# The last seven weight loads of a decoder layer issued from GpSimd's queue in place of SyncE's

## The chip, the cores and the metric

The kernel runs on all 8 cores of one Trainium2 chip. Each core has its own TensorE (PE), VectorE (DVE), ScalarE (ACT), GpSimd (POOL) and SyncE (SP), and 16 DMA engines that bring data from device memory. The metric is device time in microseconds (us) of the slowest core.

## The reference

One layer of a decoder on 256 tokens of width 1024. Two attentions (a block-sparse one and a latent one) are gated, mixed and normalised into h. Then come the expert stage and the end of the layer, which are what matters here:

```python
q = (ht @ w_q)                      # routing: 8 heads, product keys
...                                 # top 16 of 128 x 128 experts per head
a = jnp.einsum('td,ted->te', xc, u_tab[ec])
w = gc * jax.nn.gelu(a, approximate=False)
peer = jnp.einsum('te,ted->td', w, v_tab[ec])
...
r = DEEPNORM_ALPHA * h + peer
ple = sigmoid(r @ w_ple_gate + b_ple_gate) * (p @ w_ple_proj)
x = layer_norm(r + ple, ln2_g, ln2_b)
```

Each token has its own 128 experts, so the rows of `u_tab` and `v_tab` are gathered by index. The last products need two weights: `w_ple_gate` (1024 x 1024) and `w_ple_proj` (256 x 1024), both float32.

## The kernel before, in words

Each core computes the final output of 32 tokens; keys and values of the attentions are computed by every core for all 256. The 32 tokens stand four times on the 128 partitions, once for each quarter of the 1024 columns (`quartered`, line 352: four matmuls of 32 output partitions for each 128 rows of a weight).

There is no scheduler. Every engine runs its own list of instructions in the order in which it is written, and semaphores tie the lists together.

- **SP** issues every weight load, in the order of need, each behind a wait that tells that its place in SBUF is free (lines 285 to 309). `load` (line 278, its issue on line 282) splits a weight into pieces with a semaphore each: `w_ple_gate` into 8 (one for each 128 rows), `w_ple_proj` into 2, 512 KB a piece. The first three pieces of `w_ple_gate` (`PLE_EARLY`) go out after the attention output (`mix_full`). The other five and the two of `w_ple_proj` wait on line 307 for the semaphore of slot 7, `uv_in[7]`, to reach 64: that is the landing of the u half of the last expert row.
- **POOL** issues the gathers (line 318, called on lines 329 and 337). A row of `uv` in device memory holds u and v of one expert, 8 KB; one gather brings one row to each of the 128 partitions, 1 MB. There are 32 experts per partition and eight slots (`uv0` to `uv7`). Gather g waits until the matmuls of gather g-8 have read its slot (`values_done`). The last two experts (`LATE`) are gathered as halves, first both u, then both v: four gathers of 4 KB rows.
- **DVE** takes the dot product of u with h (line 858), ACT its gelu (line 665), DVE makes a diagonal of the weights (line 850), and PE adds the weighted v rows into a bank (line 546). After the last one DVE forms r (line 865), PE transposes it (line 366), and PE multiplies it with `w_ple_gate` and pT with `w_ple_proj` (line 556 and 558, matmuls recorded on line 361), each piece behind its own semaphore (`arrived`, line 270). DVE joins the two (line 871), and the second layer norm and the store follow.

Of the kernel before, what the change touches and what calls it, by code (L numbers as in the profile page):

```python
# [25 lines left out]
KD = D // P  # L26
# [18 lines left out]
KP = PLE // P  # L45
EXPERTS = NK * NK
GATHERS = PH * TK // Q
SLOTS = 8
LATE = 2
PLE_EARLY = 3  # L50
# [187 lines left out]
def program(nc, io):  # L238
    m = memory(nc)
# [14 lines left out]
    with ExitStack() as ctx:  # L254
        ps = [ctx.enter_context(nc.psum_tensor(f"bank{b}", [P, 512], F32)) for b in range(8)]
        s = {n: ctx.enter_context(nc.semaphore(n)) for n in SIGNALS}
        loaded = {n: [ctx.enter_context(nc.semaphore(f"{n}_piece{i}_in")) for i in range(count)] for n, count in PIECES.items()}
        v_in = [ctx.enter_context(nc.semaphore(f"late_v{i}_in")) for i in range(LATE)]
        uv_in = [ctx.enter_context(nc.semaphore(f"uv_slot{i}_in")) for i in range(SLOTS)]
# [16 lines left out]
        @block.sync  # L276
        def _(sp):
            def load(name, pieces=None):
                steps = m[name].shape[1] // PIECES[name]
                for i in range(PIECES[name]) if pieces is None else pieces:  # L280
                    k = slice(i * steps, (i + 1) * steps)
                    sp.dma_start(m[name][:, k], io[name][:, k]).then_inc(loaded[name][i], 16)  # L282


            for i in range(PIECES["xT"]):
                load("xT", [i])
                load("w_ckv", [i])
            for name in ("rows4", "consts", "w_k", "w_q", "w_cq", "w_v", "w_kv_up", "w_q_up", "w_gate0"):
                load(name)

            sp.wait_ge(s["cq_full"], 1)
            load("w_gate1")
            sp.wait_ge(s["v_full"], 1)
            load("w_br")
            sp.wait_ge(s["gate_full"], 1)
            load("w_out")
            sp.wait_ge(s["gate_full"], 2)
            load("pwq0")
            sp.wait_ge(s["qup_full"], 1)
            sp.wait_ge(s["vm_full"], NT)  # L300
            load("subk")
            sp.wait_ge(s["branch_full"], 2)
            load("pwq1")
            sp.wait_ge(s["mix_full"], 1)
            load("w_ple_gate", range(PLE_EARLY))

            sp.wait_ge(uv_in[(GATHERS - 1) % SLOTS], 16 * (GATHERS // SLOTS))
            load("w_ple_gate", range(PLE_EARLY, KD))
            load("w_ple_proj")

            sp.wait_ge(s["out_ready"], 1)
            sp.dma_start(io["out"], m["y_out"][:]).then_inc(s["out_written"], 16)
            sp.wait_ge(s["out_written"], 16)

        @block.gpsimd
        def _(pool):
            def gather(dst, table, index, arrived):
                pool.indirect_dma_start(out=dst, out_offset=None, in_=table, in_offset=bass.IndirectOffsetOnAxis(ap=index, axis=0)  # L318
                                        ).then_inc(arrived, 16)


            for g in range(GATHERS - LATE):
                if g % TK == 0:
                    pool.wait_ge(s["experts_ready"], g // TK + 1)
                if g >= SLOTS:
                    pool.wait_ge(s["values_done"], g - SLOTS + 1)
                else:
                    pool.wait_ge(s["pq_full"], g // (SLOTS // 2) + 1)
                gather(m[f"uv{g % SLOTS}"][:], io["uv"], m["expert"][:, g:g + 1], uv_in[g % SLOTS])

            halves = io["uv"].rearrange("e (w d) -> (e w) d", w=2)
            pool.wait_ge(s["late_experts_ready"], 1)
            for w in range(2):
                for i in range(LATE):
                    g = GATHERS - LATE + i
                    pool.wait_ge(s["values_done"], g - SLOTS + 1)
                    gather(m[f"uv{g % SLOTS}"][:, w * D:(w + 1) * D], halves, m["half_row"][:, w, i:i + 1],
                           (uv_in[g % SLOTS], v_in[i])[w])

        @block.tensor  # L340
        def _(pe):
# [225 lines left out]
        def _(act):  # L567
# [81 lines left out]
            for e, (pq, turned, _) in enumerate(ROUTE_BANKS):  # L649
                two = slice(2 * e, 2 * e + 2)  # L650
                act.wait_ge(s["pq_full"], e + 1)
                copy(m["pq"][:, two, :].rearrange("p i d -> p (i d)"), ps[pq][:, 0:2 * DKH]).then_inc(s["pq_ready"], 1)
                act.wait_ge(s["pqT_full"], e + 1)
                copy(m["pqT"][:, two, :].rearrange("p i d -> p (i d)"), ps[turned][:, 0:2 * P]).then_inc(s["pqT_ready"], 1)
                act.wait_ge(s["hrep_full"], 2 * e + 2)
                copy(m["h_rep"][:, e * 512:(e + 1) * 512], ps[(2, 7)[e]][:, :]).then_inc(s["hrep_ready"], 1)
# [18 lines left out]
        def _(dve):  # L675
# [102 lines left out]
            def top16(pairs):  # L778

                for src, _, vals, _ in pairs:  # L780
                    dv.done(nc.vector.max(vals[:, 0:8], src))  # L781
                dv.wait(dve)
                for src, rest, vals, idx in pairs:
                    dv.done(nc.vector.match_replace(rest, vals[:, 0:8], src, LOWEST))
                    dv.done(nc.vector.max_index(idx[:, 0:8], vals[:, 0:8], src))
                dv.wait(dve)
                for _, rest, vals, _ in pairs:
                    dv.done(nc.vector.max(vals[:, 8:16], rest))
                dv.wait(dve)
                for _, rest, vals, idx in pairs:  # L790
                    dv.done(nc.vector.max_index(idx[:, 8:16], vals[:, 8:16], rest))
                dv.wait(dve)
# [171 lines left out]
```

## Time and profile before

| what | value |
|---|---|
| time of the runs, median | 251.3 us (251.15, 251.3, 251.53) |
| span of the profiled execution, slowest core (core 5) | 249.9 us |
| spans of its other cores | 247.0 to 249.5 us |
| median of the runs less that span | 1.4 us |
| busy on core 5: PE / DVE / ACT / POOL | 143.2 / 81.9 / 41.0 / 37.5 us |
| bytes moved by DMA on core 5 | 78.87 MB, mean 316 GB/s over the span |

The profile is of one execution; for it the span of each core is on record, and what lies around a span shows only as the difference to the median of the runs. The profile divides the span into the instructions of each engine, tells what ended each wait, and gives the share of time in which the 16 DMA engines had a packet under way.

### The profile page before, as it was taken

What the parts mean: (1) busy time and instruction counts of PE and PEld (TensorE: products, weight loads), DVE (VectorE), ACT (ScalarE), POOL (GpSimd) and SP (SyncE); (2) the same over time, 40 slices, a digit from 0 to 9 for tenths busy, and PEclk for the clock granted to TensorE, in tenths of its full rate; (3) what the DMA queues carried; (4) which work ended last, traced back from release to release, by engine and by line L of the source; (5) the groups of instructions that cost most, each with busy time, mean ns of one, the idle gap of its engine ahead of it and who ended that gap; (6) DMA issues with size and microseconds to landing.
All of it is one profiled execution on the core that took longest, in us unless ns stands there. A gap on an engine that the chain in (4) does not pass through costs nothing.

```text
span 249.9 us, 2998 instructions; the slowest of 8 cores (247.0 to 249.9 us)
## 1 busy us (share of the span) xinstructions
PE 143.2 (57%) x1235; PEld 64.5 (26%) x1235; DVE 81.9 (33%) x246; ACT 41.0 (16%) x109; POOL 37.5 (15%) x38
## 2 busy tenths in 40 slices
PE   0799999999978745655360243233333333436743
PEld 0574448447545312322120000000000000001312
DVE  1003004000311300208439864445444444445003
ACT  2006004203153420120040400000000000003021
POOL 0000000000000000000370083223322425200000
PEclk9998899999999996599855555555555555555685
DMA  5999999999999999999999999999999999997960
GB/s 93 360 353 327 325 350 353 353 341 330 315 321 345 329 338 351 334 337 355 306 351 340 345 342 338 324 338 332 349 337 333 340 342 346 345 313 189 273 206 21
DMA packets 11396, 78.87 MB, mean 316 GB/s; under 512 B 1268, under 2 KB 1396, under 8 KB 4340
## 3 DMA queue, kind: packets, MB, share of 16 engines
q1 hardware_dynamic: 6488, 45.14, 55.2%
q0 software_dynamic: 4896, 33.56, 39.2%
q8 instruction: 9, 0.15, 0.2%
q14 instruction: 3, 0.02, 0.0%
HBM read 78.56 MB, written 0.13 MB: 315 GB/s over the span
## 4 chain that ended last, share of the span: by engine, by line
DMA 48%; PE 34%; DVE 6%; SPq 4%; issue 3%; ACT 2%; POOL 1%; POOLq 0%; DVEq 0%
DMA uv<-uv_dram,expert 21%; DMA pwq<-pwq_dram 13%; PE bank L348 12%; PE bank L361 8%; DMA uv<-uv_dram,half_row 6%; DMA w_ple_proj<-w_ple_proj_dram 5%; PE bank L376 4%; SPq L282 4%; DMA w_ckv<-w_ckv_dram 3%; PE bank L546 2%; PE bank L366 2%; POOL uv L318 1%; PE bank L382 1%; PE bank L429 1%; PE bank L437 1%
## 5 line engine op out<-in xcount | busy, mean ns | idle before, releaser
L546 PE MATMUL bank<-uv,w_diag 128*32 128x256 f32 x256 | 34.6, 634 | 66.3 <-DVE w_diag L850 66.3
L318 POOL DMA_INDIRECT uv<-uv_dram,expert x30 | 32.5, 1084 | 172.1 <-DVE expert L824 121.6
L858 DVE SCALAR_TENSOR_TENSOR uv<-uv,h_rep 128x1024 f32<-128x1024 f32 x32 | 39.2, 1229 | 43.0 <-DMA uv<-uv_dram,expert 42.1
L546 PEld LDWEIGHTS bank<-uv,w_diag 128*32 128x32 f32 x256 | 6.5, 140 | 94.4 <-DVE w_diag L850 94.4
L665 ACT ACTIVATE act_gelu<-act 128x1 f32<-128x1 f32 x32 | 6.5, 203 | 81.8 <-DVE uv L858 81.8
L348 PE MATMUL bank<-w_k,xT 128*128 128x512 f32 x32 | 15.7, 654 | 0.0
L376 PE MATMUL bank<-w_ckv,xT 128*128 128x288 f32 x32 | 10.5, 500 | 8.1 <-DMA w_ckv<-w_ckv_dram 8.1
L361 PE MATMUL bank<-pwq,hT 128*32 128x256 f32 x128 | 9.7, 439 | 8.5 <-DMA pwq<-pwq_dram 8.5
L348 PE MATMUL bank<-w_v,xT 128*128 128x512 f32 x32 | 13.9, 592 | 0.0
L376 PEld LDWEIGHTS bank<-w_ckv,xT 128*128 128x128 f32 x32 | 7.6, 241 | 10.6 <-DMA xT<-xT_dram 8.1
L850 DVE TENSOR_SCALAR w_diag<-consts,act_gelu,gates 128x32 f32<-128x32 f32 x32 | 9.5, 297 | 0.1
L348 PEld LDWEIGHTS bank<-w_k,xT 128*128 128x128 f32 x32 | 6.6, 208 | 9.1 <-issue 9.1
L361 PE MATMUL bank<-w_out,mergedT 128*32 128x256 f32 x64 | 5.1, 447 | 5.6 <-DMA w_out<-w_out_dram 5.1
L348 PEld LDWEIGHTS bank<-w_v,xT 128*128 128x128 f32 x32 | 6.0, 190 | 7.2 <-issue 7.2
L361 PEld LDWEIGHTS bank<-pwq,hT 128*32 128x32 f32 x128 | 3.9, 123 | 14.0 <-DMA pwq<-pwq_dram 10.9
L361 PE MATMUL bank<-w_gate,xT 128*32 128x256 f32 x128 | 7.3, 380 | 0.0
L361 PE MATMUL bank<-w_ple_gate,rT 128*32 128x256 f32 x64 | 5.4, 485 | 3.1 <-DMA w_ple_gate<-w_ple_gate_dram 2.7
L781 DVE MAX8 topv<-bank 128x8 f32<-128x128 f32 x4 | 1.0, 289 | 17.8 <-PE bank L531 17.8
L727 DVE RECIPROCAL small<-small 128x1 f32<-128x1 f32 x1 | 0.2, 164 | 17.1 <-ACT small L618 17.1
L318 POOL DMA_INDIRECT uv<-uv_dram,half_row x4 | 4.8, 1188 | 4.3 <-PE bank L546 3.8
L230 DVE TENSOR_TENSOR rope_tmp<-k,consts 128x128 f32<-128x128 f32 x2 | 0.6, 294 | 13.2 <-ACT k L569 13.1
L361 PEld LDWEIGHTS bank<-w_gate,xT 128*32 128x32 f32 x128 | 4.1, 110 | 2.7 <-issue 0.2
(203 smaller groups left out, 152.6 us busy)
## 6 DMA issues: line engine op xcount, KB each, us to landing
w_gate<-w_gate_dram SPq DMA_DIRECT2D x2, 4096.0 KB, 38.7
pwq<-pwq_dram SPq DMA_DIRECT2D x8, 1024.0 KB, 27.6
w_br<-w_br_dram SPq DMA_DIRECT2D x2, 2048.0 KB, 23.2
w_out<-w_out_dram SPq DMA_DIRECT2D x4, 1024.0 KB, 20.9
w_ple_gate<-w_ple_gate_dram SPq DMA_DIRECT2D x8, 512.0 KB, 10.4
w_k<-w_k_dram SPq DMA_DIRECT2D x2, 1024.0 KB, 10.9
w_q<-w_q_dram SPq DMA_DIRECT2D x1, 2048.0 KB, 18.0
w_cq<-w_cq_dram SPq DMA_DIRECT2D x1, 2048.0 KB, 23.9
```

The costliest lines, as they stand in the source:

```text
L282: sp.dma_start(m[name][:, k], io[name][:, k]).then_inc(loaded[name][i], 16)
L318: pool.indirect_dma_start(out=dst, out_offset=None, in_=table, in_offset=bass.IndirectOffsetOnAxis(ap=index, axis=0)).then_inc(arrived, 16)
L348: last = nc.tensor.matmul(ps[bank + n][:, 0:cols], m["xT"][:, k, n * P:(n + 1) * P], m[name][:, k, :], start=(k == 0), stop=(k == KD - 1))
L361: last = nc.tensor.matmul(tile(bank, c, at, at + cols), stationary(k), w[:, k, c * cols:(c + 1) * cols], start=(first and k == 0), stop=(k ...
L366: return nc.tensor.transpose(ps[bank][0:width, at:at + P], x, ident)
L376: last = nc.tensor.matmul(ps[n][:, 0:CKR], m["xT"][:, k, n * P:(n + 1) * P], m["w_ckv"][:, k, :], start=(k == 0), stop=(k == KD - 1))
L382: nc.tensor.matmul(ps[4 + i][:, :], m["rows4"][:, R_SEL:R_SEL + P], m["rows4"][:, i * 512:(i + 1) * 512], start=True, stop=True).then_inc( ...
L429: last = nc.tensor.matmul(ps[c // 2][:, c % 2 * T:(c % 2 + 1) * T], m["w_kv_up"][:, k, c * P:(c + 1) * P], m["ckvT"][:, k, :], start=(k == ...
L546: last = nc.tensor.matmul(tile(7, c, 0, DQ), m["w_diag"][:, g % WE, :], m[f"uv{g % SLOTS}"][:, D + c * DQ:D + (c + 1) * DQ], start=(g == 0 ...
L665: nc.scalar.activation(m["act_gelu"][:, g:g + 1], m["act"][:, g:g + 1], ACT.Gelu).then_inc(s["gelu_ready"], 1)
L850: nc.vector.tensor_scalar(m["w_diag"][:, g % WE, :], tok, m["act_gelu"][:, g:g + 1], m["gates"][:, g:g + 1], ALU.mult, ALU.mult).then_inc( ...
L858: nc.vector.scalar_tensor_tensor(out=u, in0=u, scalar=1.0, in1=m["h_rep"][:], op0=ALU.mult, op1=ALU.mult, accum_out=m["act"][:, g:g + 1]). ...
```

## The change

SP no longer issues the seven late loads and no longer waits for the last u half. GpSimd issues them, as the last entries of its list, behind its last gather, with no wait of their own. The semaphores, sizes, sources and destinations are the same, and so is what PE waits for.

```diff
             sp.wait_ge(s["mix_full"], 1)
             load("w_ple_gate", range(PLE_EARLY))
 
-            sp.wait_ge(uv_in[(GATHERS - 1) % SLOTS], 16 * (GATHERS // SLOTS))
-            load("w_ple_gate", range(PLE_EARLY, KD))
-            load("w_ple_proj")
-
             sp.wait_ge(s["out_ready"], 1)
...
                     gather(m[f"uv{g % SLOTS}"][:, w * D:(w + 1) * D], halves, m["half_row"][:, w, i:i + 1],
                            (uv_in[g % SLOTS], v_in[i])[w])
+
+            for k in range(PLE_EARLY, KD):
+                pool.dma_start(m["w_ple_gate"][:, k], io["w_ple_gate"][:, k]).then_inc(loaded["w_ple_gate"][k], 16)
+            for k in range(KP):
+                pool.dma_start(m["w_ple_proj"][:, k], io["w_ple_proj"][:, k]).then_inc(loaded["w_ple_proj"][k], 16)
```

## Rows read from the trace of the kernel before

**Rows 1.** The page: chain that ended last by engine, DMA queues, DMA issues.
```profile
DMA 48%; PE 34%; DVE 6%; SPq 4%; issue 3%; ACT 2%; POOL 1%; POOLq 0%; DVEq 0%
...
q1 hardware_dynamic: 6488, 45.14, 55.2%
q0 software_dynamic: 4896, 33.56, 39.2%
...
w_ple_gate<-w_ple_gate_dram SPq DMA_DIRECT2D x8, 512.0 KB, 10.4
```

**Rows 2.** Waits of SP's queue, core 5: us in total, times, longest.
```profile
SPq L282 <- DMA uv<-uv_dram,half_row: 123.8, 1, 123.8
```

**Rows 3.** Chain that ended last, in order of time, core 5, its end.
```profile
210.66 16.24 DMA uv<-uv_dram,half_row
...
226.91 0.33 SPq L282
...
229.38 0.62 SPq L282
...
230.05 12.71 DMA w_ple_proj<-w_ple_proj_dram
...
242.80 1.08 PE bank L361 x8
...
247.27 0.48 DVE y_out L689
```

**Rows 4.** Stretches of core 5; the last three columns: granted clock, DMA share, GB/s.
```profile
215.00:224.00 9.00, 3.24 (x24) 0.60 (x24) 3.84 (x8) 0.54 (x3) 0.00 (x0) 0.50 0.98 338
224.00:226.00 2.00, 1.08 (x8) 0.20 (x8) 1.19 (x4) 0.20 (x1) 0.00 (x0) 0.50 0.65 231
226.00:228.00 2.00, 1.08 (x8) 0.20 (x8) 1.95 (x4) 0.20 (x1) 0.00 (x0) 0.50 0.38 111
228.00:232.00 4.00, 2.85 (x19) 0.72 (x18) 1.19 (x7) 1.97 (x4) 0.00 (x0) 0.50 0.92 208
232.00:242.00 10.00, 5.85 (x72) 2.57 (x72) 0.20 (x1) 1.52 (x2) 0.00 (x0) 0.84 0.96 283
242.00:244.00 2.00, 1.58 (x14) 0.39 (x10) 0.05 (x1) 0.35 (x2) 0.00 (x0) 0.50 0.03 12
```

**Rows 5.** Timeline of core 5: GpSimd's last gathers, and DVE beside them.
```profile
207.77 1.23 DVE L858 SCALAR_TENSOR_TENSOR uv<-uv,h_rep 128x1024 f32<-128x1024 f32 x1 [1.74 <-DMA uv<-uv_dram,expert]
207.96 1.84 POOL L318 DMA_INDIRECT uv<-uv_dram,half_row  x1 [2.92 <-PE bank L546]
...
211.86 1.04 POOL L318 DMA_INDIRECT uv<-uv_dram,half_row  x1 [0.27 <-issue]
...
213.17 0.94 POOL L318 DMA_INDIRECT uv<-uv_dram,half_row  x1 [0.27 <-issue]
```

**Rows 6.** All gathers of core 5, by their line: duration ns min/median/max.
```profile
L318 POOL DMA_INDIRECT uv<-uv_dram,expert x30: 932/936/1969, 122.1 to 204.1; - x30
```

**Rows 7.** Timeline of GpSimd, core 5: its first eight gathers, first and last.
```profile
122.10 1.07 POOL L318 DMA_INDIRECT uv<-uv_dram,expert  x1 [121.65 <-DVE expert L824]
...
130.68 0.94 POOL L318 DMA_INDIRECT uv<-uv_dram,expert  x1 [0.27 <-issue]
```

**Rows 8.** Timeline of core 5: last expert dots and matmuls, the last products.
```profile
225.42 1.22 DVE L858 SCALAR_TENSOR_TENSOR uv<-uv,h_rep 128x1024 f32<-128x1024 f32 x1 [0.81 <-DMA uv<-uv_dram,half_row]
...
228.42 2.22 PE L546 MATMUL bank<-uv,w_diag 128*32 128x256 f32 x16 [0.42 <-DVE w_diag L850]
...
232.30 4.15 PE L361 MATMUL bank<-w_ple_gate,rT 128*32 128x256 f32 x48 [0.43 <-ACT rT L569]
...
238.04 0.64 PE L361 MATMUL bank<-w_ple_gate,rT 128*32 128x256 f32 x8 [1.59 <-DMA w_ple_gate<-w_ple_gate_dram]
...
242.80 1.08 PE L361 MATMUL bank<-w_ple_proj,consts 128*32 128x256 f32 x8 [0.42 <-DMA w_ple_proj<-w_ple_proj_dram]
...
243.95 0.42 DVE L871 SCALAR_TENSOR_TENSOR z<-ple,bank 128x256 f32<-128x256 f32 x1 [11.75 <-PE bank L361]
```

**Rows 9.** Timeline of core 0: its products with the gate weight.
```profile
231.18 6.02 PE L361 MATMUL bank<-w_ple_gate,rT 128*32 128x256 f32 x64 [0.43 <-ACT rT L569]
```

## The prediction

> **What bounds the kernel now.** I read the page first, then SP's waits, then the chain that ended last, and last the stretches around its end. The page says that DMA carries 48% of the chain, and that the gathers run on a queue of their own, q0, beside the loads' q1 [rows 1]. SP's longest wait is the one that the change removes: 123.8 us for a half row of `uv` [rows 2]. A long wait by itself costs nothing, since SP has nothing else to do; what counts is what stands behind it. The chain shows that. It runs through a half gather that lands at 226.90 (210.66 + 16.24), then through SP's issues from 226.91 on, then through the transfer of the last piece of `w_ple_proj`, issued at 230.05 and landed at 242.76, then through that piece's eight matmuls, which end at 243.88, and 6.0 us of layer norm and store to the end of the span [rows 3]. So on core 5 the end is set by when the last of seven loads lands.
>
> The stretches tell whether those loads could land earlier [rows 4]. From 215 to 224 the 16 DMA engines are busy 0.98 of the time and move 338 GB/s. From 224 to 226 the share is 0.65 and from 226 to 228 it is 0.38: some engines have finished their part of the last gathers and have nothing queued, because SP is still waiting for the slowest one. From 228 to 232 the share is back, but only 208 GB/s arrive. From 232 to 242 it is 0.96 at 283 GB/s, and at 242 to 244 it is over. The hole from 224 to 228 is what the change can fill.
>
> **The change, part by part.**
>
> *SP's wait and its seven issues go.* Behind them SP has only the store of the output, which waits for DVE until the very end, so SP itself gains and loses nothing.
>
> *The issues go to GpSimd.* Its last gather starts at 213.17 and takes 0.94 us, and 0.27 us lie between two in a row [rows 5]. The first load is therefore issued from 213.17 + 0.94 + 0.27 = 214.4 on. A direct load issued by GpSimd does not occur in this trace; the nearest row is the gather, 932 to 1969 ns, median 936 [rows 6]. Seven of them take 7 x (0.94 + 0.27) = 8.5 us at the median and 7 x (1.97 + 0.27) = 15.7 us at the longest, so the last is issued between 222.9 and 230.1; before, it went out at 230.05 [rows 3]. I take the median, with one or two long ones: some 225. The long ones have a cause that shows: the gather of 207.96 took 1.84 us and began inside a dot product of DVE that ran from 207.77 to 209.00, and 1.84 less the usual 0.94 is about the rest of that dot [rows 5]. The Trainium skill (DMA: Bandwidth & Descriptors, SWDGE vs HWDGE vs iDMA) says that GpSimd writes its descriptors into SBUF, where certain DVE instructions lock it out, and that loads from SP are immune to this. It speaks against the change, and this trace agrees that such a delay exists, at 0.9 us a time; if all seven met it, the sum would use the 15.7 us above, which is no later than SP's issues.
>
> *The loads stand behind the gathers on q0.* Nothing queued there before them is pushed back on an engine, since they come after. GpSimd had eight gathers under way in a row with no longer pause than 0.27 us, from 122.10 to 130.68 [rows 7]; if the queue holds no more than eight, the loads are issued one by one as gathers land, and still before the engines run dry.
>
> *What the DMA engines then do.* After 224.00 core 5 moves 2 x 231 + 2 x 111 + 4 x 208 + 10 x 283 + 2 x 12 = 4370 KB [rows 4], of which seven loads of 512 KB (3670 KB in thousands of bytes) [rows 1] and so 700 KB of gathers. Without the hole the gathers' rest takes 700/338 = 2.1 us, to 226.1. The loads then take 3670/338 = 10.9 us at the gathers' rate (to 237.0) or 3670/283 = 13.0 us at the rate that they had themselves (to 239.1). The loads' own rate came at full share, 0.96, so I take that. To it comes a ragged end: the 16 engines do not finish together on q0. The gathers' end cost 2 x 0.35 + 2 x 0.62 = 1.9 us of share; the loads' end on SP's queue cost next to nothing (0.96, then 0.03) [rows 4]. I take the middle, 1.0: the last piece lands at 240.1 (between 237.0 and 241.0), in place of 242.76, and its matmuls end at 240.1 + 0.04 + 1.08 = 241.2.
>
> *PE's own work, which is late next.* r needs the last experts, whose sixteen matmuls begin at 228.42, and the products with `w_ple_gate` start at 232.30 [rows 8]; the change brings none of that forward. Core 0 ran its 64 gate products in 6.02 us [rows 9], so on core 5 they end at 238.3 at the earliest; the sixteen of `w_ple_proj` take 2 x 0.64 = 1.3 us or 2 x 1.08 = 2.2 us (eight took either, by the granted clock) [rows 8]. PE by itself ends between 239.6 and 240.5. Loads that run on the free engines also take memory from the last gathers. Their price is at least nothing and at most the 1.9 us of share that these had to spare; I take 0.5, since the two last u halves already landed some 1.5 us apart (dots at 225.42 and from there without a wait, SP's release at 226.91), and 512 KB at 338 GB/s is 1.55 us. PE then ends between 240.1 and 241.0, just under the 241.2 of the data.
>
> *Sum.* 243.88 - 241.2 = 2.7 us earlier, and the 6.0 us after it stay: a span of 247.2. The median of the runs stands 1.4 us above the span of the profiled execution; I carry that over: 251.3 - 2.7 = 248.6 us.
>
> **Rivals.**
>
> *PE becomes the bound.* If the loads run at the gathers' 338 GB/s and end sharply (237.0), the end is PE's 239.6 to 240.5: 3.4 to 4.3 us earlier, 247.0 to 247.9. For it: the hole is gone and the engines, out of step, no longer ask for the same piece together. Against it: 283 GB/s at full share over 10 us.
>
> *No gain: the slowest DMA engine decides.* A piece has landed only when all 16 engines have brought their part. The fast engines would start the loads at 224, but the slowest has its gathers until about 229 (the last matmuls of the experts end at 230.64 [rows 8]); if it then needs as long for its seven parts as before, the last one lands where it did. The share of 0.65 and 0.38 shows that engines differ by some 4 us at the end of q0. Against it: when others are done, the slow ones have the memory to themselves, and over 215 to 224 all kept the same pace, at share 0.98. The time would be 250.8 to 251.8, or up to 1.5 us less where the slow engine catches up partly. The Trainium skill (DMA: Bandwidth & Descriptors, Latency and other measured facts) says that two of the engines are usually slower in traces, and guesses that GpSimd's descriptor rings are the cause, which a load on SP's queue would not meet. By it the loads would inherit the gathers' raggedness; the trace agrees that q0 ends raggedly and q1 sharply.
>
> *Slower: GpSimd's issues become the bound.* If a direct load took GpSimd long, the seventh would be issued at 214.4 + 7t, and its data need some 2 us more. Later than 243.3 (the old 242.76 and 0.5 us) it lands from t = 3.8 us on; the longest gather took 1.97 us with its pause still below that. At t = 4.5 us the last landing would be 247.9, and the time 256.4.
>
> **How the numbers follow.** No change is told from one of 0.2%, 0.5 us, in this kernel. My forecast, 1.7 to 3.4 us earlier, has a chance of 0.58; PE's bound 0.22; the slowest engine 0.14, of which 0.06 with a gain between 0.5 and 1.7 us and 0.08 within 0.5; slower 0.06. Faster is then 0.58 + 0.22 + 0.06 = 0.86, the same 0.08, slower 0.06. The range runs from PE's earliest end (247.0, and a little for a clock that rises earlier: 246.8) to the partial catching up (250.6), and leaves out 0.14 for the cases of no gain and a loss and a little below.
>
> **What would show it.** In the trace after: GpSimd shows seven issues of about 1 us from 214.4 on; the DMA share stays near 1 from 224 to 232; the wait for `w_ple_proj` ends near 240.1 and r is formed within 0.5 us of 230.70; the last gate products wait less. I am wrong if the dot of the last u half or r moves by more than 2 us, if the issues take over 2 us each, or if the share is full and the last piece still lands after 242: then the loads were bound by memory or by one engine, and the hole cost nothing.

## The result and the profile after

The changed kernel takes 249.95 us (median of 5 runs, 248.87 to 250.64) against 251.53 us of the kernel before (5 runs, 251.15 to 251.76). The ratio on record is 0.9911, with a 95% interval of 0.9887 to 0.9935: 2.2 us faster (1.6 to 2.8). The two medians alone lie 1.6 us apart, at the small end of that interval; the second series, f1 below, gives 2.5 us. The forecast was 2.7 us and 248.6 us, in a range of 246.8 to 250.6. The profiled execution has spans of 245.2 to 246.9 us where before had 247.0 to 249.9. Core 7 is the slowest of after, core 5 was that of before. In the mean of the eight cores the last of the seven loads lands at 239.7 us in place of 241.8.

The page of after (core 4, whose span of 246.7 us is within 0.2 us of core 7's) has the seven loads on the gathers' queue: q0 grew by the 3.67 MB that q1 lost. In the chain GpSimd's issues stand where SP's stood [rows 1].

```profile
DMA 48%; PE 34%; DVE 6%; POOL 3%; issue 3%; ACT 2%; SPq 2%; POOLq 1%; DVEq 0%
...
q1 hardware_dynamic: 5480, 41.47, 50.1%
q0 software_dynamic: 5904, 37.23, 44.4%
...
w_ple_gate<-w_ple_gate_dram POOLq DMA_DIRECT2D x5, 512.0 KB, 19.7
```

The chain of after that ended last, in order of time (start, us, what). Lines behind line 307 moved: gathers are recorded on 314, the last products on 362.

```profile
212.68 2.70 POOL w_ple_gate L337 x5
...
215.84 24.37 DMA w_ple_proj<-w_ple_proj_dram
...
240.25 0.78 PE bank L362 x8
...
244.16 0.49 DVE y_out L690
```

The chain has the shape of before [rows 3], only earlier: the last piece of `w_ple_proj` lands at 240.21 in place of 242.76, eight matmuls follow, and the rest takes 5.9 us in place of 6.0. The eight matmuls take 0.78 us in place of 1.08: the granted clock is 0.70 from 240 to 244, part of the time at the 2.4 GHz level, where it was 0.50 (the 1.2 GHz level) from 242 to 244 in before [rows 4], after longer waits of PE. In the mean of the eight cores that is 0.2 us of the gain, and 0.3 us from e0 to f1 below. From issue to landing that piece takes 24.4 us, twice as long as before, because it waits in the queue behind the gathers: a long transfer time that costs nothing.

The stretches of after, core 7 (last three columns: granted clock, DMA share, GB/s; the share adds up packet times and can read a little over 1).

```profile
215.00:224.00 9.00, 2.83 (x24) 0.61 (x24) 4.35 (x10) 0.61 (x3) 1.42 (x3) 0.50 0.98 324
224.00:226.00 2.00, 1.20 (x16) 0.20 (x8) 1.44 (x3) 0.20 (x1) 0.00 (x0) 0.50 1.02 293
226.00:228.00 2.00, 0.90 (x12) 0.20 (x8) 1.75 (x4) 0.54 (x2) 0.00 (x0) 0.50 0.97 283
228.00:232.00 4.00, 2.95 (x23) 0.77 (x19) 0.72 (x3) 1.43 (x3) 0.00 (x0) 0.50 1.00 319
232.00:240.00 8.00, 6.27 (x72) 2.70 (x64) 0.00 (x0) 1.41 (x2) 0.00 (x0) 0.69 0.77 250
240.00:244.00 4.00, 2.02 (x14) 1.26 (x14) 1.38 (x5) 1.23 (x5) 0.00 (x0) 0.70 0.01 4
```

The hole of before, a share of 0.65 and 0.38 from 224 to 228 [rows 4], is gone: 1.02 and 0.97. It is gone on all eight cores: in before each has a microsecond between 225 and 228 with a share of 0.19 to 0.51, in after none falls below 0.83 between 224 and 232. In its place the end is ragged, 0.77 over the last eight microseconds.

The timeline of after, core 7: GpSimd's last gather and its loads, the last experts, and the last products with their waits.

```profile
211.74 0.94 POOL L314 DMA_INDIRECT uv<-uv_dram,half_row  x1 [0.27 <-issue]
212.67 2.71 POOL L337 DMA_DIRECT2D w_ple_gate<-w_ple_gate_dram  x5
...
215.32 1.10 POOL L339 DMA_DIRECT2D w_ple_proj<-w_ple_proj_dram  x2
...
227.68 2.24 PE L547 MATMUL bank<-uv,w_diag 128*32 128x256 f32 x16 [1.10 <-DVE w_diag L851]
...
229.98 0.42 DVE L866 SCALAR_TENSOR_TENSOR r<-h,bank 128x256 f32<-128x256 f32 x1 [2.00 <-PE bank L547]
...
231.58 5.22 PE L362 MATMUL bank<-w_ple_gate,rT 128*32 128x256 f32 x56 [0.43 <-ACT rT L570]
...
237.77 0.74 PE L362 MATMUL bank<-w_ple_gate,rT 128*32 128x256 f32 x8 [0.97 <-DMA w_ple_gate<-w_ple_gate_dram]
...
239.00 0.74 PE L362 MATMUL bank<-w_ple_proj,consts 128*32 128x256 f32 x8 [0.50 <-DMA w_ple_proj<-w_ple_proj_dram]
...
240.25 0.73 PE L362 MATMUL bank<-w_ple_proj,consts 128*32 128x256 f32 x8 [0.51 <-DMA w_ple_proj<-w_ple_proj_dram]
```

PE now runs 56 of its 64 gate products without a stop and waits 0.97 + 0.50 + 0.51 = 2.0 us for the last three pieces. Before, 48 ran through, and with the waits of 1.59 and 0.42 us [rows 8] and the two below (core 5), those for the two weights came to 2.7 + 1.6 = 4.3 us.

```profile
239.75 0.64 PE L361 MATMUL bank<-w_ple_gate,rT 128*32 128x256 f32 x8 [1.07 <-DMA w_ple_gate<-w_ple_gate_dram]
...
241.58 0.80 PE L361 MATMUL bank<-w_ple_proj,consts 128*32 128x256 f32 x8 [1.19 <-DMA w_ple_proj<-w_ple_proj_dram]
```

Data is still the bound, but PE is only 2.0 us behind it.

### The profile page after: what moved, and what is told of

It is laid out like the page before. It is cut to its first block, busy times and chain, and to the rows that moved or that the text cites. A ratio compares the mean times of both kernels' runs of the same rounds, so it can differ in the third digit from the quotient of the medians.

```text
span 246.7 us, 2998 instructions; the slowest of 8 cores (245.2 to 246.9 us)
## 1 busy us (share of the span) xinstructions
PE 145.5 (59%) x1235; PEld 65.3 (26%) x1235; DVE 81.7 (33%) x246; ACT 41.0 (17%) x109; POOL 41.5 (17%) x45
## 4 chain that ended last, share of the span: by engine, by line
DMA 48%; PE 34%; DVE 6%; POOL 3%; issue 3%; ACT 2%; SPq 2%; POOLq 1%; DVEq 0%
DMA uv<-uv_dram,expert 22%; DMA pwq<-pwq_dram 14%; PE bank L349 12%; DMA w_ple_proj<-w_ple_proj_dram 10%; PE bank L362 8%; PE bank L377 4%; DMA w_ckv<-w_ckv_dram 3%; POOL uv L314 2%; PE bank L547 2%; PE bank L367 2%; SPq L282 2%; PE bank L383 1%; PE bank L430 1%; PE bank L438 1%; DVE uv L859 1%
## 5 line engine op out<-in xcount | busy, mean ns | idle before, releaser
L362 PE MATMUL bank<-pwq,hT 128*32 128x256 f32 x128 | 12.9, 558 | 6.2 <-DMA pwq<-pwq_dram 6.2
L377 PE MATMUL bank<-w_ckv,xT 128*128 128x288 f32 x32 | 10.0, 482 | 8.3 <-DMA w_ckv<-w_ckv_dram 8.3
L362 PEld LDWEIGHTS bank<-pwq,hT 128*32 128x32 f32 x128 | 4.8, 151 | 14.0 <-DMA pwq<-pwq_dram 9.3
L362 PE MATMUL bank<-w_ple_gate,rT 128*32 128x256 f32 x64 | 6.2, 567 | 0.4 <-ACT rT L570 0.4
```

The lines of the kernel that those rows point to most:

```text
L362: last = nc.tensor.matmul(tile(bank, c, at, at + cols), stationary(k), w[:, k, c * cols:(c + 1) * cols], start=(first and k == 0), stop=(k ...
L377: last = nc.tensor.matmul(ps[n][:, 0:CKR], m["xT"][:, k, n * P:(n + 1) * P], m["w_ckv"][:, k, :], start=(k == 0), stop=(k == KD - 1))
```

## The experiments

Theories. **Bytes:** the 16 DMA engines are the bound from the first gather on, so idle time of theirs is time lost; the change filled a hole, and who fills it doesn't matter. **Issuer:** GpSimd's cheaper issues or its queue give the gain. **PE:** PE's own products set the end. All kernels were timed against the kernel before, in 6 to 12 runs each against 16 to 23 of it, on three chips; before took 253.2 to 253.4 us there. Ratios below 1 are faster.

| run | ratio to before | 95% interval |
|---|---|---|
| e0 the kernel before, again | 1.0009 | 0.9981 to 1.0037 |
| f1 the changed kernel, again | 0.9901 | 0.9878 to 0.9925 |
| e1 GpSimd, with SP's old wait | 1.0021 | 0.9998 to 1.0044 |
| e2 SP, after slot 5's landing | 0.9886 | 0.9843 to 0.9929 |
| f4 SP, after slot 3's landing | 1.0132 | 1.0101 to 1.0162 |
| e3 SP, when GpSimd issues | 1.0254 | 1.0201 to 1.0307 |
| f3 all loads ahead of the gathers | 1.0240 | 1.0209 to 1.0270 |
| g1 one piece early, nine late | 1.0044 | 1.0019 to 1.0070 |
| g4 four early, six late | 0.9901 | 0.9880 to 0.9921 |
| g5 five early, five late | 0.9953 | 0.9930 to 0.9977 |
| f2 gate pieces on GpSimd, w_ple_proj on SP | 1.0004 | 0.9982 to 1.0026 |
| h1 as f2, PE's order changed | 0.9944 | 0.9921 to 0.9967 |

**e0 and f1: both kernels again.**

> The kernel before, unchanged, so that the span of every core stands beside the time of each run. In the changed kernel the times lie 2.1 to 3.7 us above the longest span of the same run; in the one profiled run of before it is about 1.4 us (median time less that span). If the part outside the spans is the same for both kernels, it is 2 to 3.7 us here too, and the gain in span (some 3 us) and the gain in time (1.6 to 2.2 us) differ only by scatter. If it is 1.4 us here, the change has put about 1.3 us outside the spans.

> The changed kernel once more, unaltered, on the same chip as the three kernels sent with it: 1.5 to 2.7 us below before (ratio 0.989 to 0.994).

e0's times lie 1.8 to 2.7 us above the longest span of the same run, so the 1.4 us that the prediction carried over (a median less the span of one other execution) was scatter. f1 lies 2.4 us above at the median, g4 and g5, which also end with GpSimd's loads, 2.0 and 1.8: nothing was moved out of the spans. f1's medians are 248.4 us in span against 251.2, and 250.6 us in time against 253.24. The gain holds in a second series.

**e1: the new issuer, the old moment.**

```diff
+            pool.wait_ge(uv_in[(GATHERS - 1) % SLOTS], 16 * (GATHERS // SLOTS))
             for k in range(PLE_EARLY, KD):
                 pool.dma_start(m["w_ple_gate"][:, k], ...)
```

> GpSimd issues the seven loads, but behind the wait that SyncE had (the landing of the last u half). Hole theory (the gain comes from loads queued before the DMA engines run dry): the hole from 224 to 228 us is back, the last piece lands near 242 to 243, and the time is that of the kernel before within 0.7 us. Issuer theory (GpSimd's queue or its cheaper issues give the gain): 1.5 to 2.5 us faster than before, as the change.

The gain is gone. The issues and the stretches of e1, core 4:

```profile
228.36 2.69 POOL L338 DMA_DIRECT2D w_ple_gate<-w_ple_gate_dram  x5 [13.23 <-DMA uv<-uv_dram,half_row]
```

```profile
226.00:228.00 2.00, 0.98 (x8) 0.10 (x8) 1.15 (x1) 0.00 (x0) 0.00 (x0) 0.50 0.85 342
228.00:232.00 4.00, 3.17 (x24) 0.63 (x24) 2.10 (x8) 1.89 (x4) 3.64 (x7) 0.50 0.38 92
```

With the wait the hole is back, a share of 0.38 from 228 to 232, right behind the landing that is waited for. In the mean of the eight cores the last load lands at 241.8, as in before. The issuer theory falls. The Trainium skill says the same in general (DMA: Bandwidth & Descriptors, Issuing engines are not separate DMA queues): another issuing engine saves only issue time.

**e2, f4, e3: the old issuer, earlier moments.** SP waits for another event in place of the last u half (`(GATHERS - 1) % SLOTS`):

```diff
+            sp.wait_ge(uv_in[(GATHERS - 3) % SLOTS], 16 * (GATHERS // SLOTS))   # e2
+            sp.wait_ge(uv_in[(GATHERS - 5) % SLOTS], 16 * (GATHERS // SLOTS))   # f4
+            sp.wait_ge(s["values_done"], GATHERS - SLOTS)                       # e3
```

> SyncE issues the loads as before, but waits for the landing of the gather two experts earlier (slot 5, at about 223.1 us in place of 226.9). Hole theory: the DMA share stays above 0.9 from 224 to 228, the last piece lands near 240, and the time is 1.5 to 2.5 us below before; r may be up to 1 us later, since two queues now share the engines that still have gathers. Queue theory (it matters that the loads stand on the gathers' own queue): r is late by more than 2 us and the gain is under 1 us.

> SyncE issues the loads when the gather of slot 3 (the fifth last expert) has landed, at about 216.7 us, between the 223 us of the run that gained as much as the change and the 213 us of the run that lost 2.5%. Two queues that share the engines: the gathers are delayed by what the loads take from them, r comes at 233 to 237, the last piece lands at 239 to 241, PE's 80 products end at 242 to 245, and the time is between 1.5 us below and 2.5 us above before. If two queues cost the gathers nothing, r stays at 230.7 and the gain is the full 2.5 us.

> SyncE issues the loads at the moment at which GpSimd does in the changed kernel (when the matmuls have freed the last slot, about 213 us), on its own queue. Theory that the order on one queue matters: loads and gathers take turns, the last u half lands 5 to 10 us later than 226, r is formed at 235 to 240 in place of 230.7, the gate products start only then, and the time is 3 to 8 us above before. Theory that only the early issue matters: as the changed kernel, 1.5 to 2.5 us below before.

The timelines of e2 (core 0), f4 (core 2) and e3 (core 5): SP's first issues and r. e3's window opens at 212.0 us, behind the first of its five issues, at 211.7. Below them, two stretches of e2, core 0.

```profile
224.93 3.22 SPq L282 DMA_DIRECT2D w_ple_gate<-w_ple_gate_dram  x5
...
234.23 0.42 DVE L865 SCALAR_TENSOR_TENSOR r<-h,bank 128x256 f32<-128x256 f32 x1 [4.67 <-PE bank L546]
...
235.84 6.29 PE L361 MATMUL bank<-w_ple_gate,rT 128*32 128x256 f32 x64 [0.43 <-ACT rT L569]
```

```profile
219.45 2.89 SPq L282 DMA_DIRECT2D w_ple_gate<-w_ple_gate_dram  x5
...
239.86 0.42 DVE L865 SCALAR_TENSOR_TENSOR r<-h,bank 128x256 f32<-128x256 f32 x1 [6.35 <-PE bank L546]
```

```profile
212.03 2.47 SPq L282 DMA_DIRECT2D w_ple_gate<-w_ple_gate_dram  x4
...
243.77 0.42 DVE L865 SCALAR_TENSOR_TENSOR r<-h,bank 128x256 f32<-128x256 f32 x1 [4.45 <-PE bank L546]
```

```profile
222.00:226.00 4.00, 1.08 (x8) 0.20 (x8) 2.11 (x4) 0.20 (x1) 0.00 (x0) 0.50 0.99 324
226.00:230.00 4.00, 2.90 (x24) 0.60 (x24) 3.48 (x10) 1.36 (x4) 0.00 (x0) 0.50 0.99 303
```

The earlier SP issues, the later r: with issues from 226.9 on [rows 3] r comes at 230.7, from 224.9 on at 234.2 (e2's slowest core), from 219.5 on at 239.9, from 211.7 on at 243.8. Two queues share the engines, and what the loads get, the gathers lose: in the mean of the eight cores e3's r comes 11.4 us later than e0's, and 3.67 MB at 338 GB/s are 10.9 us. r was later than expected in f4 (233 to 237) and in e3 (235 to 240), and f4's time, 3.3 us above before, missed its expectation too (at most 2.5).

e2 gains as much as the change: its share has no hole, 0.99 from 222 to 230, and on its slowest core PE's 80 products run through behind a late r and set the end. Each theory was right on one half of e2. Its r is 2.7 us later than e0's in the mean of the cores, as the queue theory had it (over 2), and its time is that of the hole theory. e3 issues when GpSimd does and is 2.5% slower. So the moment gives the gain, and the gathers' own queue makes an early moment harmless, because there the loads stand behind the gathers.

**f3, g1, g4, g5: how many pieces go early.** f3 is the kernel before with all loads behind `mix_full`; the others are the changed kernel with another constant:

```diff
-PLE_EARLY = 3
+PLE_EARLY = 1        # g1; 4 in g4, 5 in g5
```

> SyncE issues all eight pieces of w_ple_gate and both of w_ple_proj after the attention output, so that nothing is loaded behind the gathers. Byte theory (the 16 DMA engines are the bound from the first gather on, and the 3.67 MB only change places): the last u half lands some 10 us later, near 237, the 80 last products then run without a wait in 6 to 9 us, and the time is 4 to 8 us above before. Rival (the loads fit into DMA time that is free ahead of the gathers): r is formed at 231 and the time is 3 to 5 us below before, since PE ends by itself at about 240.

> The changed kernel with one piece of w_ple_gate ahead of the gathers in place of three, so nine pieces go behind them. Byte theory: gathers and r come about 3 us earlier, the last piece lands when it did (near 240), and the time is that of the changed kernel within 0.7 us. PE theory (PE's own products set the end of the changed kernel): the end comes 1 to 3 us earlier than in the changed kernel.

> The changed kernel with four pieces of w_ple_gate ahead of the gathers in place of three. Byte theory: r comes 1.5 us later (near 231.5), PE's products end without a wait at 240 to 241, the last piece lands near 240: the two bounds meet, and the time is that of the changed kernel within 0.8 us (ratio to before 0.988 to 0.994), so no better split is to be had.

> The changed kernel with five pieces of w_ple_gate ahead of the gathers in place of three, so five pieces go behind them. Byte theory: gathers and r come about 3 us later (r near 233), the last piece lands near 240 all the same, PE's 80 products then end near 241.5, and the time is 0 to 1.5 us above the changed kernel. Were the loads' landing no longer the bound (PE theory), it would be a full 3 us above it.

The timeline of f3, core 4:

```profile
242.46 0.42 DVE L862 SCALAR_TENSOR_TENSOR r<-h,bank 128x256 f32<-128x256 f32 x1 [1.85 <-PE bank L543]
...
244.06 5.43 PE L358 MATMUL bank<-w_ple_gate,rT 128*32 128x256 f32 x64 [0.43 <-ACT rT L566]
```

r comes 11.8 us later than before, and 10.9 us later than e0's in the mean of the eight cores: 3.67 MB at 338 GB/s are 10.9 us. No DMA time was free for the seven pieces ahead of the gathers. g4 equals the change and g5 loses half of its gain, as r moves back: to 232.8 and 234.9 in the mean of the cores, against 231.1 in f1 and later than expected (231.5 and 233). In g5 PE becomes the bound; on its slowest core, 3, the 80 products run without a wait:

```profile
235.14 0.42 DVE L866 SCALAR_TENSOR_TENSOR r<-h,bank 128x256 f32<-128x256 f32 x1 [1.93 <-PE bank L547]
...
236.75 6.08 PE L362 MATMUL bank<-w_ple_gate,rT 128*32 128x256 f32 x64 [0.43 <-ACT rT L570]
```

g1 was expected to equal the change and is slower than before. Part of the cause is at the other end of the gathers; stretches of g1 (core 1), and below them of before (core 5):

```profile
122.00:126.00 4.00, 2.14 (x28) 1.01 (x32) 3.01 (x8) 0.00 (x0) 0.49 (x1) 0.86 0.53 186
126.00:130.00 4.00, 3.02 (x36) 1.27 (x26) 0.11 (x1) 2.27 (x4) 3.20 (x4) 0.50 0.37 115
```

```profile
122.00:126.00 4.00, 2.02 (x21) 0.59 (x16) 0.00 (x0) 0.00 (x0) 3.09 (x4) 0.56 1.00 314
126.00:130.00 4.00, 2.76 (x30) 1.27 (x26) 1.02 (x6) 2.54 (x4) 3.19 (x4) 0.50 1.03 359
```

Routing must end before the first gather goes out (122.1 us in before [rows 7], 125.5 on this core of g1). The early pieces are what the DMA engines do meanwhile; with one in place of three, core 1 loses 4 x 0.47 + 4 x 0.63 = 4.4 us of share. Core 1 is the worst: over the same 8 us the eight cores lose 1.6 us in the mean (0.3 on core 7), and those of f1 lose nothing. g1 is 3.6 us slower than f1 on the same chip (254.22 against 250.60), and its last load lands 2.6 us later in the mean of the cores. So the early hole stands for some 1.6 of these 2.6 us, and the rest is open. My expectation looked at the end alone; the miss fits the bytes theory in part.

**f2 and h1: one part alone, and the order in PE's list.** In f2 GpSimd issues the five gate pieces, SP the two of `w_ple_proj` behind its old wait:

```diff
-            for k in range(KP):
-                pool.dma_start(m["w_ple_proj"][:, k], ...)
...
+            sp.wait_ge(uv_in[(GATHERS - 1) % SLOTS], 16 * (GATHERS // SLOTS))
+            load("w_ple_proj")
```

> One part of the change alone: GpSimd issues the five pieces of w_ple_gate behind its last gather, SyncE still issues the two of w_ple_proj behind its old wait (about 226.9). Byte theory (the gain is the hole that is filled, whoever fills it): five pieces are enough to keep the DMA engines busy until SyncE's two come, so the last piece lands near 240 and the time is that of the changed kernel within 0.7 us (ratio to before 0.988 to 0.993). Rival (the gain lies with each moved piece): five sevenths of it or less, ratio 0.993 to 0.996.

Both were wrong: no gain at all. f2, core 5, its stretches, and its issues and last products:

```profile
224.00:226.00 2.00, 0.25 (x4) 0.20 (x8) 1.45 (x3) 0.20 (x1) 0.00 (x0) 0.50 0.99 313
226.00:228.00 2.00, 0.83 (x8) 0.00 (x0) 1.43 (x3) 0.17 (x1) 0.00 (x0) 0.50 1.02 346
```

```profile
215.57 2.69 POOL L340 DMA_DIRECT2D w_ple_gate<-w_ple_gate_dram  x5
...
228.61 1.00 SPq L282 DMA_DIRECT2D w_ple_proj<-w_ple_proj_dram  x2
...
239.94 1.08 PE L363 MATMUL bank<-w_ple_gate,rT 128*32 128x256 f32 x8 [2.56 <-DMA w_ple_gate<-w_ple_gate_dram]
...
242.61 1.08 PE L363 MATMUL bank<-w_ple_gate,rT 128*32 128x256 f32 x8 [0.17 <-DMA w_ple_gate<-w_ple_gate_dram]
...
243.46 1.93 PE L363 MATMUL bank<-w_ple_proj,consts 128*32 128x256 f32 x16
```

There is no hole. But SP's two pieces, issued 13 us after the gate pieces (228.6 against 215.6), overtake them on the other queue, and the last gate piece lands last, at 242.56. PE's list has the gate products first, so 24 products stand behind that landing, 2.8 us, where the changed kernel has 8 and 0.8 us. The loads as a whole end no later: in the mean of the eight cores f2's last piece lands at 240.8 and f1's at 240.6, but from there to DVE's joining it takes 2.4 us in f2 and 0.8 in f1. A second kernel tests this: the same loads, but PE takes `w_ple_proj` ahead of the last two gate pieces.

```diff
-            quartered(4, 0, DQ, of("rT"), "w_ple_gate", first=False).then_inc(s["logits_full"], 1)
-            quartered(2, 0, DQ, lambda k: pT[:, k, :], "w_ple_proj").then_inc(s["proj_full"], 1)
...
+            gate(range(KD - 2))                    # the same products, piece by piece
+            quartered(2, 0, DQ, lambda k: pT[:, k, :], "w_ple_proj").then_inc(s["proj_full"], 1)
+            gate(range(KD - 2, KD)).then_inc(s["logits_full"], 1)
```

> The run with the gate pieces alone on GpSimd showed no gain: its DMA engines were never idle, but SyncE's two pieces overtook the gate pieces, the last gate piece landed last, and 24 products stood behind it in PE's list in place of 8. Here PE takes the products with w_ple_proj ahead of the last two gate pieces; the loads are as in that run. If the order in PE's list against the order of landing cost the gain, 8 products and the sigmoid (0.4 us) follow the last landing, and the time is 1 to 2 us below before (ratio 0.992 to 0.996). If the loads themselves land too late, the time stays that of before within 0.5 us.

h1 is 0.9944: 0.6% of the 1.0% comes back by the order alone. The rest of the change's gain does not, and its chain (core 1) shows what still stands behind the late gate pieces:

```profile
240.68 1.71 PE bank L363 x16
242.39 1.75 PE bank L562 x16
...
244.16 0.39 ACT ple L681
```

Sixteen gate products and the sigmoid still end the chain there. So the change gains because the loads are queued before the engines run dry, and because one queue keeps the pieces in the order in which PE takes them. Full engines alone, which is what the bytes theory asks for, are not enough: f2 has them and gains nothing.

None of the kernels beats the change: e2, g4 and f1 agree within their intervals.

## Why the prediction was right

- *The bound and the hole.* The step "SP is still waiting for the slowest one" held: e1 brings the wait back, and with it the hole and the time.
- *GpSimd's issues* were sized wrong without harm: seven at 0.94 + 0.27 us, 8.5 us in all, were forecast; five took 2.71 us and two 1.10, 3.8 us together, with no pause. None shows the 1.8 us that gathers beside DVE's dots show [rows 5]: the delay that was weighed did not appear on these seven.
- *The transfer.* Forecast: landing at 240.1, from 283 GB/s and 1.0 us of ragged end. Measured on core 7: 240.21. That they meet is luck, for two terms were off in opposite directions. From 224 on, 2 x 293 + 2 x 283 + 4 x 319 + 8 x 250 = 4428 KB move by 240, in 2 x 1.02 + 2 x 0.97 + 4 x 1.00 + 8 x 0.77 = 14.1 us of share: 313 GB/s, at which the loads' 3670 KB take 11.7 us and not 13.0. The ragged end cost 8 x 0.23 = 1.8 us and not 1.0.
- *What the hole was worth* is less than the forecast had it, since the ragged end takes most of it back. The forecast's sum brings core 5's idle time from 3.4 us (18.8 us from 224 to 242.76, less 15.4 of share) down to 1.0. Measured from 224 to the last landing, the engines are idle 3.0 us in before and 2.6 in after, and 3.1 in e0 and 2.3 in f1 (means of eight cores), while the landing moves by 2.1 and 1.7 us. The rest is a higher rate in the busy time: 305 GB/s for a full share in before and 329 in after, 311 in e0 and 331 in f1 (part of the first pair's 2.1 us is that 5% fewer bytes were left at 224). No run shows why the rate rises.
- *The last products.* The end of PE was forecast at 241.2 and is 241.0: the last piece lands 0.1 us later, and its eight products take 0.78 us in place of the 1.08 that the sum had.
- *r* was to come 0.5 us later. On the profiled cores it comes 0.7 us earlier (229.98 against 230.70), core 7 against core 5; in the mean of the eight cores 0.8 us earlier from before to after and 0.3 us later from e0 to f1 (230.8 and 231.1). The cores of f1 alone differ by 3.6 us, so the term is neither shown nor refuted.
- *PE next in line.* It waits 2.0 us in all for the last three pieces, so the rival in which PE sets the end was 2 us away, where the forecast had put 0.2 to 1.1 us. The PE theory of the experiments falls for the change; e2 and g5 show it come true when r is late.
- *The slowest engine* decided part of it: the end is ragged (0.77 over 232 to 240), as the rival had it, and its 1.8 us are near the most that the forecast allowed (1.9), not its 1.0. The higher rate kept it from eating the gain.
- *Slower* was out of reach: an issue takes 0.54 us, and the loss would have begun at 3.8.
- *The size.* 2.7 us were forecast, 2.2 (1.6 to 2.8) measured, 2.5 in f1. The absolute time is 1.35 us above the forecast: 0.2 us of that is the slower series of before (251.53 against 251.3), and 1.1 us that the medians lie only 1.6 us apart, of which 0.5 would be left with the gain of 2.2 us.

## What to carry to other kernels

When the DMA engines are the bound, read their share slice by slice and look for who holds back the next transfer: a wait for a landing on the issuing engine opens a hole about as long as the spread of the engines' ends (the 16 parts of the last u half landed 5.1 us apart on core 5 of before, from 221.8 to 226.9). Count the idle time at the end as well: here the filled hole came back in good part as a ragged end. Queue the next loads early on the queue of the transfers that they must not disturb; on another queue the same early issue shares the engines with these and can cost more than the hole. And keep the order of landing the order of use: f2 filled the hole and gained nothing.

## What the runs showed of the hardware

- A direct load of 512 KB takes GpSimd 0.54 us to issue, without a pause, where a gather of 128 rows takes 0.94 us and 0.27 us of pause.
- Queues share the engines and do not serve the older transfer first: in f2, core 5, two loads issued 13 us after five others landed ahead of the last two of these.
- A full share is not one rate. Core 5 of e1 moves 320 GB/s at a share of 0.99 from 215 to 224, and 408 at 1.03 from 229 to 233. What sets the rate was not tried, so these runs do not tell whether the engines or the memory behind them are the bound.
- The ragged end is not a property of GpSimd's queue. The last piece's 16 partial landings are 3.0 us apart on core 7 of after (237.3 to 240.2) and 2.9 us on core 0 of e2, on SP's queue (238.8 to 241.7), where gathers ran beside it. SP's loads alone show it too: those that landed from 91 to 121 us in before, ahead of the first gather, have their parts 2.8 to 3.5 us apart on core 5 and 3.8 to 4.5 on core 0. The sharp end that the prediction saw on SP's queue, 1.6 us (241.2 to 242.8), stands behind engines that had all stopped first. The Trainium skill's guess (DMA: Bandwidth & Descriptors, Latency and other measured facts) puts slow engines down to GpSimd's descriptor rings; these runs don't bear that out for this end. Which engines are the slow ones was not tried.
